# Query projection, scores and choice of experts in four parts of one head pair; two gate units move to VectorE in latent attention

## The chip, the cores and the metric

The kernel runs on the eight cores of one Trainium2 chip, each with its own share of the tokens and no exchange between them. The metric is the device time of the slowest core in microseconds; lower is better. Each core has TensorE (PE, with its weight loads PEld), VectorE (DVE), ScalarE (ACT), GpSimd (POOL), SyncE (SP), and 16 DMA engines that all its queues share.

## What is computed

One layer of a diffusion transformer on 512 latent tokens and 256 context tokens of width 2048: an adaLN modulation, a token mixing from two attentions (neighbourhood and latent attention) with gates and an output projection, and a channel mixing that takes 16 of 16384 experts per head and token. The change touches the start of the channel mixing and where the modulation's last gate (`gt2`) is computed:

```python
mod = (silu(c) @ w_ada + b_ada)                      # 6 sections; the last is gt2
h2 = modulate(rms(x, g_pre_ffn), sh2, sc2)
q = (h2 @ peer_w_query).reshape(t, 8, 2, 128)        # 8 heads, 2 halves of a key
sc = einsum('thpk,hpnk->thpn', q, subkeys)           # 128 scores for each half
v1, i1 = top_k(sc[:, :, 0], 16)
v2, i2 = top_k(sc[:, :, 1], 16)
cand_s = (v1[..., :, None] + v2[..., None, :]).reshape(t, 8, 256)
cand_i = (i1[..., :, None] * 128 + i2[..., None, :]).reshape(t, 8, 256)
top_s, pos = top_k(cand_s, 16)
idx = take_along_axis(cand_i, pos, axis=-1)
gate = softmax(top_s)
out = einsum('thk,thkd->td', gate * gelu(einsum('td,thkd->thk', h2, u[idx])), v[idx])
x = x + gt2 * rms(out, g_post_ffn)
```

## The kernel before

**Tokens and weights.** Each core owns 64 of the latent tokens. Products of its own rows use TensorE in two halves of 64 columns, so one PSUM bank holds 64 tokens twice, with different output columns in the upper and the lower half. Weights are read once, as *units* of 128 x 2048 numbers (1 MB; some are smaller), in the order of the list `UNITS`. SP issues one DMA per unit into a ring `w` of 16384 columns, which is eight full units, with 12 semaphores in turn. Before each issue SP waits until what lay at the place has been used: on `unit_done`, which TensorE raises after each unit, and on `a_used`, which DVE raises after each *fill* (`FREE_AFTER`, a table worked out from the order of the units). SP takes the units strictly in turn, so a wait for one holds all that follow.

**Fills.** The adaLN sections for the second half of the layer are not products on TensorE. DVE takes 1 MB of `w_ada` as a unit called `fill` and adds it, scaled by a column of the conditioning, to one row of sums in `acc` (L681 in `fill`). The first 48 fills make three sections; `GT2_DVE` = 8 more make half of the last section `gt2`. The other half, `GT2_UNITS` = 8 units named `gt2`, is done by TensorE with `gt2_unit` at the very end of the list (L1445). The place of every fill in the order of the weights is set by hand (`fillers(n)`); in the seven steps of latent attention by `ML_FILLERS` (2, 2, 2, 2, 1, the rest, 0). In each step s, DVE does its part of one softmax (L791 to L770) or of an output, and then the fills that stand ahead of the step's following weights (`fill_before`). TensorE does the score products of step s, two `gate` units, the transposition of the probabilities and the values (L1315, L1056, L1335, L1345).

**Order at the end of the list.** `wb` and `wa` (branch projections), 16 units `wo` (output projection), 16 units `wq` (query projection), then `gt2`. `wo` and `wq` are read one after the other as they land.

**Choice of experts, before.** For j in 0, 1: eight units of `wq` make 1024 query columns in bank 6 + j (L1056), four heads. ACT copies them (`q_sb`, L579), TensorE transposes them (L1373), ACT copies (`qT`, L581), TensorE multiplies with the subkeys (L1432), ACT copies the scores (`sc`, L584), and DVE chooses in a chain of small operations that wait for each other by `after()`: `top16` on four groups of 128 scores (MAX8, FIND_INDEX8, MATCH_REPLACE8), sums of the pairs (`cand`), `top16` on two groups of 256, and the expert numbers by comparing with `iota` (L891 to L900), which end in `sel_i`. Each half goes to its own rows of partitions, two heads in each.

**Behind the choice.** TensorE transposes `sel_i` (L1459), but in its own order it has first to take all `gt2` units except the last two; then come these two and the transposition of the expert gates `sel_g`. DVE makes `idx` from it (L906), and POOL issues gathers, 64 of rows of `peer_u` and then 64 of `peer_v` (L332), each up to 1 MB, into 14 slots. The first seven slots lie where nothing is in use by then; the others lie in the ring, so POOL waits for the last `gt2` unit before it uses them. Between the gathers POOL makes one-hots for the placing of the experts (L350). DVE multiplies the `peer_u` rows with h2 and adds up (L1004, the *dots*); TensorE adds up the `peer_v` rows (L1478).

## Time and profile before

| | |
|---|---|
| median of 3 runs | 1095.53 us (1094.52 to 1096.52) |
| the profiled execution, its own time | 1093.65 us |
| its span on the slowest core (core 1) | 1091.8 us |
| spans of the eight cores | 1085.3 to 1091.8 us |
| PE, DVE, ACT, POOL busy on core 1 | 84%, 41%, 18%, 20% of the span |
| DMA | 358.69 MB, 329 GB/s in the mean |

A profile is one execution, taken on all cores; unless a row says otherwise it is of core 1, and its times are microseconds from the start of that core's span. The time of an execution contains some 2 us beside the span. "x8" behind a row is a number of instructions merged into it; a float32 product shows as two instructions. What stands in brackets is how long the engine had been idle and what ended that.

### The profile page before, as it was taken

The numbers are of one execution on the slowest core, as the hardware profiler recorded it, in microseconds if no ns is written. First come the engines' busy times: TensorE is split into PE (matmuls) and PEld (weight loads), VectorE is DVE, ScalarE is ACT, GpSimd is POOL, SyncE is SP. The second block draws the span as 40 slices with busy tenths as digits, with TensorE's granted clock in tenths as the row PEclk, the third lists the DMA queues.
The fourth block names the chain that finished last, engine by engine and source line by source line (L and its number), as shares of the span: only waits on it lengthen the run. The fifth ranks groups of instructions, "written<-read, shape, count | busy, mean of one in ns | idle before, by whom it ended". The sixth has DMA issues, their size and how long they took to land.

```text
span 1091.8 us, 11662 instructions; the slowest of 8 cores (1085.3 to 1091.8 us)
## 1 busy us (share of the span) xinstructions
PE 915.3 (84%) x4402; PEld 446.8 (41%) x4402; DVE 452.8 (41%) x857; ACT 199.3 (18%) x651; POOL 215.6 (20%) x263
## 2 busy tenths in 40 slices
PE   0589999899999999999999767764668888797886
PEld 0234444454444444446575212212336665453333
DVE  4720066553333312322532001565999999500001
ACT  4211112110000000321111101021117883200000
POOL 3000000000000000000000000019967785354420
PEclk9879999999999999999999998976799998899999
DMA  8999999999999999999889999989999999999996
GB/s 270 344 339 338 341 339 337 340 317 330 343 300 337 344 338 326 343 343 329 299 284 339 345 341 336 344 296 324 343 339 323 338 340 330 340 339 335 343 328 235
DMA packets 55671, 358.69 MB, mean 329 GB/s; under 512 B 8906, under 2 KB 9946, under 8 KB 15450
## 3 DMA queue, kind: packets, MB, share of 16 engines
q1 hardware_dynamic: 34560, 236.49, 63.8%
q0 software_dynamic: 18464, 116.22, 31.4%
q10 hardware_dynamic: 2592, 5.25, 1.6%
q8 instruction: 35, 0.57, 0.2%
q14 instruction: 20, 0.16, 0.1%
HBM read 375.44 MB, written 0.52 MB: 344 GB/s over the span
## 4 chain that ended last, share of the span: by engine, by line
PE 50%; DMA 28%; DVE 14%; issue 3%; POOL 2%; ACT 1%; SPq 1%; DVEq 0%; POOLq 0%; ACTq 0%
DVE slot L1004 10%; PE ps L1056 9%; DMA slot<-peer_v,v_idx 8%; PE ps L1144 8%; PE ps L1188 7%; PE ps L1097 5%; DMA w<-wq 4%; DMA w<-wo 4%; PE ps L1478 4%; DMA w<-ckv 3%; DMA x_rest<-x_restT 2%; PE ps L1315 2%; PE ps L1345 2%; DMA w<-ada 2%; DMA w<-va 2%
## 5 line engine op out<-in xcount | busy, mean ns | idle before, releaser
L332 POOL DMA_INDIRECT slot<-peer_u,idx x64 | 66.7, 1043 | 755.9 <-DVE idx L906 722.9
L681 DVE SCALAR_TENSOR_TENSOR acc<-w,c,acc 128x2048 f32<-128x2048 f32 x56 | 131.6, 2350 | 148.2 <-DMA w<-fill 147.0
L1004 DVE SCALAR_TENSOR_TENSOR slot<-slot,ps 128x1024 f32<-128x1024 f32 x128 | 150.8, 1213 | 13.8 <-PE ps L1469 13.6
L1478 PE MATMUL ps<-slot,wz 128*64 128x512 f32 x512 | 119.0, 613 | 21.3 <-DMA slot<-peer_v,v_idx 20.6
L1469 PE MATMUL ps<-h_parts,halves_r 128*128 128x512 f32 x256 | 99.4, 483 | 30.0 <-DVE slot L1004 25.6
L1144 PE MATMUL ps<-x_kv,w 128*128 128x448 f32 x256 | 99.3, 547 | 3.1 <-DMA w<-ka 3.1
L1478 PEld LDWEIGHTS ps<-slot,wz 128*64 128x64 f32 x512 | 56.8, 224 | 82.9 <-DMA slot<-peer_v,v_idx 41.7
L1188 PE MATMUL ps<-w,x_kv 128*128 128x512 f32 x192 | 84.4, 596 | 0.6 <-DMA w<-va 0.6
L1056 PE MATMUL ps<-w,h_own 128*64 128x512 f32 (+1 forms) x384 | 83.8, 579 | 0.0
L332 POOL DMA_INDIRECT slot<-peer_v,v_idx x64 | 63.4, 991 | 78.7 <-PE ps L1478 57.9
L1144 PEld LDWEIGHTS ps<-x_kv,w 128*128 128x128 f32 x256 | 48.8, 193 | 53.2 <-issue 48.6
L1469 PEld LDWEIGHTS ps<-h_parts,halves_r 128*128 128x128 f32 x256 | 43.6, 210 | 62.9 <-DVE slot L1004 58.0
L1035 DVE TENSOR_TENSOR zn<-ps,gate 128x512 f32<-128x512 f32 x2 | 1.4, 691 | 142.1 <-ACT h L652 142.0
L1188 PEld LDWEIGHTS ps<-w,x_kv 128*128 128x128 f32 x192 | 35.8, 190 | 47.4 <-issue 45.3
L1056 PEld LDWEIGHTS ps<-w,h_own 128*64 128x64 f32 x384 | 26.1, 137 | 49.0 <-issue 48.0
L1097 PE MATMUL ps<-w,x_kv 128*128 128x512 f32 x96 | 45.3, 608 | 0.7 <-DMA w<-ckv 0.7
L1056 PE MATMUL ps<-w,yT 128*64 128x512 f32 x128 | 31.0, 604 | 17.7 <-DMA w<-wo 17.7
L606 ACT ACTIVATE spare<-ps,minus 128x128 f32<-128x128 f32 x128 | 45.4, 383 | 1.2 <-PE ps L1516 1.1
L1069 PE MATMUL ps<-w,csilu 128*32 128x256 f32 x512 | 37.1, 439 | 9.6 <-DMA w<-ada 9.2
L360 POOL TENSOR_SCALAR slot_q<-place_c,ab 128x128 f32<-128x128 f32 x64 | 38.6, 616 | 1.9 <-ACT spare L606 0.7
L1056 PE MATMUL ps<-w,h2T 128*64 128x512 f32 x128 | 31.1, 627 | 6.6 <-DMA w<-wq 6.6
L707 DVE TENSOR_TENSOR mod<-ps,vecs 128x8 f32<-128x8 f32 x8 | 1.0, 161 | 75.5 <-PE ps L1079 75.5
(296 smaller groups left out, 1076.3 us busy)
## 6 DMA issues: line engine op xcount, KB each, us to landing
w<-fill SPq DMA_DIRECT2D x56, 1024.0 KB, 12.7
w<-ada SPq DMA_DIRECT2D x32, 1024.0 KB, 21.0
w<-gate SPq DMA_DIRECT2D x32, 1024.0 KB, 11.2
w<-wo SPq DMA_DIRECT2D x16, 1024.0 KB, 22.1
w<-wq SPq DMA_DIRECT2D x16, 1024.0 KB, 22.2
w<-ka SPq DMA_DIRECT2D x8, 1024.0 KB, 10.5
w<-qa SPq DMA_DIRECT2D x8, 1024.0 KB, 14.2
w<-va SPq DMA_DIRECT2D x8, 1024.0 KB, 14.2
```

The lines of the kernel that those rows point to most:

```text
L332: pool.indirect_dma_start(slot[n % SLOTS][:, :], None, a[src], bass.IndirectOffsetOnAxis(ap=rows, axis=0), bounds_check=last_row, oob_is_e ...
L360: last = pool.tensor_scalar(M.slot_q[:, i, :], M.place_c[:, 0:P], M.ab[:, t, 1:2], None, ALU.is_equal)
L606: last = act.activation(M.spare[:, i, :], ps[:, b % 2, P * i:P * i + P], ACT.Relu, bias=M.minus[:, 0:1], accum_out=M.ab[:, 2 * b + i // 2, ...
L681: dve.scalar_tensor_tensor(M.acc[:, section, :], M.w[:, PLACE[n]:PLACE[n] + SIZE["fill"]], M.c1[:, k:k + 1], M.acc[:, section, :], ALU.mul ...
L1004: dve.scalar_tensor_tensor(rows, rows, 1.0, psf[:, 512 * b:512 * b + 1024], ALU.mult, ALU.mult, accum_out=M.dots[:, t, j:j + 1]).then_inc( ...
L1056: t = pe.matmul(ps[half(h), bank, 0:width], xT[:, k0 + k, :], w[:, k, h, :], start=first and k == 0, stop=last and k == n - 1)
L1069: t = pe.matmul(ps[32 * q:32 * q + 32, 7, 0:256], M.csilu[:, 2 * k:2 * k + 32], w[:, kk, 256 * q:256 * q + 256], start=(k == 0), stop=(k = ...
L1097: pe.matmul(ps[:, c, :], whole_chunk(c, k), w[:, i, :], start=(k == 0), stop=(k == KD - 1))
L1144: t = pe.matmul(ps[:, K_BANKS[b % 2], 0:NKV], w[:, k, :], M.x_kv[:, k, :], start=(k == 0), stop=(k == KD - 1))
L1188: pe.matmul(ps[:, 1 + c, :], M.x_kv[:, k, P * c:P * c + P], w[:, k - k0, :], start=(k == 0), stop=(k == KD - 1))
L1469: last = pe.matmul(ps[:, 4 + 2 * (n % BC_SLOTS) + h, :], M.halves_r[:, t:t + 1].to_broadcast([P, P]), M.h2_parts[:, 2 * j + h, :], start=T ...
L1478: last = pe.matmul(ps[half(h), j, :], M.wz[:, :, TILES[n]], slot[(OWN + n) % SLOTS][:, at:at + 512], start=(n == 0), stop=(n == OWN - 1))
```

## The change

It has two parts.

**Four parts of one head pair.** The loop over two halves becomes one over `CHOICE_PARTS` = 4. The query weights are stored in another order on the host: unit 4 j + i now holds four blocks of 128 input rows for 2 x 256 columns, the queries of one head pair, where it held two blocks for 2 x 512 columns. Four units make a part, by `query_unit`. The copies, the transposes, the score products and the DVE chain each take half as much and come twice as often.

```diff
+CHOICE_PARTS = 4
+Q_BANKS = (6, 7, 6, 7)
...
-            for j in range(2):
-                act.wait_ge(unit_done, done("wq", 8 * j + 7))
-                act.activation(M.q_sb[:, j, :], ps[:, 6 + j, :], ACT.Copy).then_inc(q_ok, 1)
+            for j in range(CHOICE_PARTS):
+                part, cols = slice(2 * j, 2 * j + 2), slice(256 * (j % 2), 256 * (j % 2) + 256)
+                act.wait_ge(unit_done, done("wq", 4 * j + 3))
...
-            for j in range(2):
+            for j in range(CHOICE_PARTS):
                 dve.wait_ge(sc_ok, j + 1)
-                top16(M.topv, M.topi, M.sc[:, 4 * j:4 * j + 4, :], M.cand2, 4)
+                top16(M.topv, M.topi, M.sc[:, 2 * j:2 * j + 2, :], M.cand2, 2)
...
-                top16(M.tv, M.tpos, M.cand, M.cand3, 2)
+                top16(M.tv, M.tpos, M.cand, M.cand3, 1)
...
-                for q in range(2):
-                    did(dve.tensor_tensor(M.eq[:, q], M.tabf[:, q].unsqueeze(3).to_broadcast([P, 2, 16, 16]),
+                did(dve.tensor_tensor(M.eq[:, :, :, :], M.tabf[:, :, :].unsqueeze(3).to_broadcast([P, 2, 16, 16]),
...
+            def query_unit(j, i):
+
+                w = w_ready("wq", 4 * j + i).rearrange("p (k h n) -> p k h n", h=2, n=256)
+                for k in range(4):
+                    for h in range(2):
+                        t = pe.matmul(ps[half(h), Q_BANKS[j], 0:256], M.h2T[:, 4 * i + k, :], w[:, k, h, :],
+                                      start=(i == 0 and k == 0), stop=(i == 3 and k == 3))
+                t.then_inc(unit_done, 1)
...
-            for j in range(2):
-                for i in range(8):
-                    pe.wait_ge(h2T_ok, i // 4 + 1)
-                    rows(6 + j, "wq", 8 * j + i, M.h2T, 2 * i, i == 0, i == 7)
+            for j in range(CHOICE_PARTS):
+                at = 256 * (j % 2)
+                for i in range(4):
+                    pe.wait_ge(h2T_ok, i // 2 + 1)
+                    query_unit(j, i)
```

**Two gate units to VectorE.** Two of the `gt2` units become fills, one more in each of the first two steps of latent attention. The bytes read are the same.

```diff
-GT2_DVE = 8
+GT2_DVE = 10
 GT2_UNITS = KD - GT2_DVE
...
-ML_FILLERS = (2, 2, 2, 2, 1, FILL, 0)
+ML_FILLERS = (3, 3, 2, 2, 1, FILL, 0)
```

On TensorE, around the end of a block of query products, this stood there before. `w,h2T` is a query product, `ident,q_sb` the transposition of the queries, `subk,qT` the scores; here are the last unit of the first eight and the first unit of the next:

```order
L1056 MATMUL ps<-w,h2T 64x512 [waits w_loaded8,h2T_ready]
L1056 MATMUL ps<-w,h2T 64x512 x3
L1373 MATMUL ps<-ident,q_sb 128x128 [waits roots,query_copied]
L1373 MATMUL ps<-ident,q_sb 128x128 x3
L1432 MATMUL ps<-subk,qT 64x128 [waits queryT_ready]
L1432 MATMUL ps<-subk,qT 64x128 x7
L1056 MATMUL ps<-w,h2T 64x512 [waits w_loaded9,h2T_ready]
```

And now, at the end of the first four units:

```order
L1424 MATMUL ps<-w,h2T 64x256 [waits w_loaded6,h2T_ready]
L1424 MATMUL ps<-w,h2T 64x256 x7
L1437 MATMUL ps<-ident,q_sb 128x128 [waits roots,query_copied]
L1437 MATMUL ps<-ident,q_sb 128x128
L1442 MATMUL ps<-subk,qT 64x128 [waits queryT_ready]
L1442 MATMUL ps<-subk,qT 64x128 x3
L1424 MATMUL ps<-w,h2T 64x256 [waits w_loaded7,h2T_ready]
```

A unit is eight products of 256 columns where it was four of 512; two transposes and four score products follow it where there were four and eight, and this stands there four times where it was twice.

On TensorE behind the last query products, `acc,ones` adds up the fills and `w,c_57` are the `gt2` units, one for each wait (the row "x3" behind each is left out); before:

```order
L1440 MATMUL ps<-acc,ones 1x512 x3
L1445 MATMUL ps<-w,c_57 1x512 [waits w_loaded5]
L1445 MATMUL ps<-w,c_57 1x512 [waits w_loaded6]
L1445 MATMUL ps<-w,c_57 1x512 [waits w_loaded7]
L1445 MATMUL ps<-w,c_57 1x512 [waits w_loaded8]
L1445 MATMUL ps<-w,c_57 1x512 [waits w_loaded9]
L1445 MATMUL ps<-w,c_57 1x512 [waits w_loaded10]
L1459 MATMUL ps<-ident,sel_i 64x64 [waits choice_ready]
L1445 MATMUL ps<-w,c_57 1x512 [waits w_loaded11]
L1445 MATMUL ps<-w,c_57 1x512 [waits w_loaded0]
L1459 MATMUL ps<-ident,sel_g 64x64 [waits expert_rows_ready,choice_ready]
```

and now:

```order
L1450 MATMUL ps<-acc,ones 1x512 x3
L1455 MATMUL ps<-w,c_57 1x512 [waits w_loaded7]
L1455 MATMUL ps<-w,c_57 1x512 [waits w_loaded8]
L1455 MATMUL ps<-w,c_57 1x512 [waits w_loaded9]
L1455 MATMUL ps<-w,c_57 1x512 [waits w_loaded10]
L1469 MATMUL ps<-ident,sel_i 64x64 [waits choice_ready]
L1455 MATMUL ps<-w,c_57 1x512 [waits w_loaded11]
L1455 MATMUL ps<-w,c_57 1x512 [waits w_loaded0]
L1469 MATMUL ps<-ident,sel_g 64x64 [waits expert_rows_ready,choice_ready]
```

Four units instead of six stand ahead of the transposition of the choice `sel_i`; two remain ahead of that of the gates `sel_g`.

On DVE in the first two steps of latent attention, `nraw` and `nmax` are the maximum of a row of scores, `rinv` and `ml_p` the division by the sum, and `acc<-w,c_57,acc` is a fill; before:

```order
L770 TENSOR_SCALAR ml_p<-ml_p,rinv 128x768
L681 SCALAR_TENSOR_TENSOR acc<-w,c_57,acc 128x2048 x2
L791 TENSOR_REDUCE nraw<-ps 128x1
L794 TENSOR_SCALAR nmax<-nraw 128x1
L768 RECIPROCAL rinv<-rsum 128x1
```

and now:

```order
L774 TENSOR_SCALAR ml_p<-ml_p,rinv 128x768
L685 SCALAR_TENSOR_TENSOR acc<-w,c_57,acc 128x2048 x3
L795 TENSOR_REDUCE nraw<-ps 128x1
L798 TENSOR_SCALAR nmax<-nraw 128x1
L772 RECIPROCAL rinv<-rsum 128x1
```

Three fills instead of two stand ahead of the next maximum, in each of these two steps. On SP the weights of these steps stand in the same order, with three fills between `gate` 25 and `gate` 26 and three between `gate` 27 and `gate` 28, and six `gt2` units at the end instead of eight.

## Rows read from the trace of the kernel before

**Rows 1.** The chain of waits, in order of time: start, length, what.
```profile
661.36 23.00 DMA w<-wq
...
686.46 22.31 DMA w<-wq
708.90 1.95 PE ps L1056 x8
```
**Rows 2.** Windows: stretch, length, busy PE, PEld, DVE, ACT, POOL, clock, DMA share, GB/s.
```profile
542.00:546.00 4.00, 4.00 (x13) 1.94 (x12) 3.71 (x2) 0.00 (x0) 0.00 (x0) 1.00 0.06 16
...
559.00:564.00 5.00, 5.00 (x30) 2.48 (x29) 4.84 (x3) 0.68 (x1) 0.00 (x0) 1.00 0.06 23
...
600.00:730.00 130.00, 89.76 (x432) 28.09 (x428) 36.47 (x130) 14.95 (x33) 0.00 (x0) 0.94 1.00 344
730.00:735.00 5.00, 4.39 (x24) 0.60 (x22) 1.94 (x12) 0.00 (x0) 2.74 (x3) 0.50 0.18 34
...
745.00:930.00 185.00, 139.12 (x861) 91.42 (x861) 169.67 (x415) 92.09 (x427) 140.09 (x186) 0.90 0.99 335
930.00:1084.00 154.00, 127.72 (x542) 62.35 (x542) 13.56 (x29) 5.55 (x16) 55.80 (x57) 0.97 0.98 333
```
**Rows 3.** The timeline from the last scores to the gathers, all engines.
```profile
714.71 0.87 DVE L859 MAX8 topv<-sc 128x8 f32<-128x128 f32 x4 [9.51 <-ACT sc L584]
...
720.81 1.04 PE L1445 MATMUL ps<-w,c 128*1 128x512 f32 x8 [1.39 <-DMA w<-gt]
...
727.28 1.88 PE L1445 MATMUL ps<-w,c 128*1 128x512 f32 x8 [1.86 <-DMA w<-gt]
...
729.50 0.19 DVE L900 SCALAR_TENSOR_TENSOR sel_i<-pick 128x32 f32<-128x32 f32 x1
729.80 0.48 PE L1459 MATMUL ps<-ident,sel_i 64*64 64x64 f32 x4 [0.64 <-DVEq L903]
730.21 3.92 PE L1445 MATMUL ps<-w,c 128*1 128x512 f32 x16
...
731.72 1.05 POOL L332 DMA_INDIRECT slot<-peer_u,idx  x1 [722.90 <-DVE idx L906]
...
749.99 1.08 POOL L332 DMA_INDIRECT slot<-peer_u,idx  x1 [0.16 <-issue]
```
**Rows 4.** The timeline at the start of the query product and of the first choice.
```profile
669.37 0.66 ACT L572 ACTIVATE h2T<-ps 128x256 f32<-128x256 f32 x2 [2.72 <-PE ps L1373]
...
690.23 0.87 DVE L859 MAX8 topv<-sc 128x8 f32<-128x128 f32 x4 [22.07 <-ACT sc L584]
```
**Rows 5.** The timeline of DVE in the first steps of latent attention.
```profile
511.36 4.80 DVE L681 SCALAR_TENSOR_TENSOR acc<-w,c,acc 128x2048 f32<-128x2048 f32 x2
519.24 0.96 DVE L791 TENSOR_REDUCE nraw<-ps 128x1 f32<-128x768 f32 x1 [3.08 <-PE ps L1316]
...
522.17 4.80 DVE L681 SCALAR_TENSOR_TENSOR acc<-w,c,acc 128x2048 f32<-128x2048 f32 x2
530.66 0.96 DVE L791 TENSOR_REDUCE nraw<-ps 128x1 f32<-128x768 f32 x1 [3.69 <-PE ps L1316]
```
**Rows 6.** SP's issues of `gate` 28 and 29, their landings, and TensorE's use.
```profile
L317 SPq DMA_DIRECT2D w<-gate x2: 328/328/328, 510.3 to 512.0; - x2
...
DMA to landing us min/median/max: 8.5/9.0/9.4
...
530.56 3.65 PE L1056 MATMUL ps<-w,h_own 128*64 128x512 f32 x16
```
**Rows 7.** The windows view of core 4 (span 1089.6 us), latent attention.
```profile
540.00:566.00 26.00, 26.00 (x158) 17.15 (x157) 12.76 (x11) 3.10 (x5) 0.00 (x0) 1.00 0.81 259
```
**Rows 8.** The windows view of core 0 and of core 1, the same stretch.
```profile
725.00:730.00 5.00, 3.62 (x22) 0.34 (x20) 2.63 (x14) 0.00 (x0) 2.95 (x3) 0.69 0.45 143
...
725.00:730.00 5.00, 2.51 (x16) 0.30 (x12) 4.52 (x10) 0.66 (x3) 0.00 (x0) 0.50 0.98 393
```

More of the change, by code:

```diff
@@ L588, in _ @@
                 act.activation(M.h2_parts[:, q, :], ps[:, WIDE_BANKS[q], :], ACT.Copy).then_inc(h2_hi_ok, 1)
-            act.wait_ge(te_ok, 2)
+            act.wait_ge(te_ok, CHOICE_PARTS)
             act.activation(M.tex[:, :, :], M.te[:, :, :], ACT.Exp).then_inc(tex_ok, 1)
@@ L893, in _ @@
                 after()
-                for q in range(2):
-                    did(dve.tensor_tensor(M.eqk[:, q], M.eq[:, q],
-                                          M.topf[:, 2 * q:2 * q + 2, :].unsqueeze(2).to_broadcast([P, 2, 16, 16]), ALU.mult))
+                did(dve.tensor_tensor(M.eqk[:, :, :, :], M.eq[:, :, :, :],
+                                      M.topf[:, :, :].unsqueeze(2).to_broadcast([P, 2, 16, 16]), ALU.mult))
                 after()
-                did(dve.tensor_reduce(M.pick[:, :, :, :], M.eqk[:, :, :, :, :], AX.X, ALU.add))
+                did(dve.tensor_reduce(M.pick[:, :, :], M.eqk[:, :, :, :], AX.X, ALU.add))
@@ L1413, in h2_on_both_halves @@
             def h2_on_both_halves():
-                pe.wait_ge(sc_ok, 1)
+                pe.wait_ge(sc_ok, 2)
                 for q in range(4):
@@ L1418, in h2_on_both_halves @@
                     pe.matmul(ps[:, WIDE_BANKS[q], :], M.halves[h, :], M.h2[h, q // 2, :], start=True, stop=True).then_inc(h2_wide, 1)
-            pe.wait_ge(subk_ld, 16)
-            for j in range(2):
-                for i in range(8):
-                    pe.wait_ge(h2T_ok, i // 4 + 1)
-                    rows(6 + j, "wq", 8 * j + i, M.h2T, 2 * i, i == 0, i == 7)
+            def query_unit(j, i):
[5 more added lines that the diff above has]
+                t.then_inc(unit_done, 1)
+            pe.wait_ge(subk_ld, 16)
+            for j in range(CHOICE_PARTS):
[3 more added lines that the diff above has]
+                    query_unit(j, i)
                 pe.wait_ge(q_ok, j + 1)
                 pe.wait_ge(root_ok, 3)
-                transposed(M.q_sb, j, 2 + j, pq_t)
+                for c in range(2):
+                    t = pe.transpose(ps[:, 2 + j // 2, at + P * c:at + P * c + P], M.q_sb[:, 2 * j + c, :], M.ident[:, :])
+                t.then_inc(pq_t, 1)
                 pe.wait_ge(qT_ok, j + 1)
-                for c in range(4):
+                for c in range(2):
                     for h in range(2):
-                        head = 4 * j + 2 * (c // 2) + h
-                        t = pe.matmul(ps[half(h), j, P * c:P * c + P], M.qT[:, 4 * j + c, half(h)], M.subk[:, 2 * head + c % 2, :],
+                        t = pe.matmul(ps[half(h), j // 2, at + P * c:at + P * c + P], M.qT[:, 2 * j + c, half(h)], M.subk[:, 4 * j + 2 * h + c, :],
                                       start=True, stop=True)
```

38 lines of the change are left out of this document (19 added, 19 removed).

## The prediction, made before the change was measured

> **What bounds the kernel now.** I read the chain of waits first. Up to the choice of experts it consists of transfers of weights: unit 7 of `wq` is issued at 661.36 and lands 23.00 us later, unit 15, the last, is issued at 686.46 and lands 22.31 us later, at 708.77 [rows 1]. The reader should see that TensorE has only 1.95 us of work behind such a landing. The windows say the same: the DMA share is 1.00 from 600 to 730 us, and 0.98 to 0.99 from 745 to 1084 us [rows 2]. The DMA engines stand still in three places of core 1, the slowest: 542 to 546 (share 0.06), 559 to 564 (0.06) and 730 to 735 us (0.18, 34 GB/s) [rows 2]. As the bytes do not change, this kernel ends earlier by as much standing time as is removed, and by hardly anything else.
>
> The third place is explained by the timeline. The last query unit is multiplied until 710.85 [rows 1]; DVE starts on the scores at 714.71; its last step starts at 729.50; TensorE transposes the choice at 729.80, and the first gather is issued at 731.72 [rows 3]. Meanwhile the eight `gt2` units, queued behind `wq`, have run out: the stream of weights ends near 730.2 (share 0.18 over the 5 us window is 0.9 us of work, part of it before 731). The first rows move at about 735.1, 3.4 us behind their issue. So the choice of experts decides when the gather stream starts, and everything behind it follows at the pace of the DMA engines.
>
> **Part 1: the choice in four parts.** Before, one half of the choice takes DVE from 714.71 to 729.69, 14.98 us; the other half began at 690.23, and DVE waited 9.51 us between them [rows 3, 4]. Now a part is one head pair, so each operation has half the instances or half the elements, at unchanged length of the chain (15 steps that wait for each other). Halving all of it gives 7.49 us, the lower bound; halving nothing gives 14.98, the upper. The fixed share of a step is bounded by the smallest one, 0.19 us for 32 elements [rows 3], about 0.16 without the elements; half of it is not saved in 15 steps: 0.08 x 15 = 1.2 us. I take 7.5 + 1.1 = 8.6 us, nearest to the lower end because most steps are long: four MAX8 are 0.87 us, 0.22 each.
>
> The lead-in shrinks too. From the end of the last product (710.85) to DVE's start is 3.86 us: three copies of 512 columns, four transposes, sixteen rows of products for scores. With half of each: a copy of 256 columns is half of 0.66 us [rows 4] plus a little, 0.36 instead of 0.60, which saves 0.7; transposes and scores save 0.3 and 0.5. That leaves 2.4 us, and DVE starts at 713.2. The product of the last unit itself, now eight products of 256 columns instead of four of 512, has the same columns; I charge 0.1 us at most.
>
> Does DVE find itself free at 713.2? The parts follow every four units, 12.2 us of transfer at 3.05 us a unit (1.05 MB at 344 GB/s [rows 2]). TensorE can start the query product at 670.0, when the first half of h2T is copied [rows 4], with units waiting; at 3.65 us for two units [rows 6] four take 7.3 us, so part 0 reaches DVE near 679.7 and ends near 688.3; part 1, held by the landing of unit 7 at 684.36 [rows 1], runs 688.8 to 697.4; part 2, 12.2 us behind it, 701.0 to 709.6. All are clear of the next. TensorE stands for 1.9 us in each part while the copies and transposes go back and forth; the units that pile up are worked off at 1.8 us each against 3.05 arriving. So the last part ends at 713.2 + 8.6 = 721.8, against 729.69.
>
> One more condition: TensorE's order puts all but two `gt2` units ahead of the transposition of the choice. That was six, the sixth worked on from 727.28 for 1.88 us [rows 3]. Now it is four, and the fourth is through at 720.81 + 1.04 = 721.85 [rows 3]. With six ahead the choice would wait until 729. The two conditions meet within 0.1 us. The transposition starts at 721.95 instead of 729.80, so the first gather is issued at 723.9 instead of 731.7: **7.85 us earlier**. The `gt2` stream also ends 6.1 us earlier, at 724.1, and rows flow from 727.2; 3.1 us of the gap stay.
>
> What is queued behind: on POOL seven gathers, then 16 one-hots, then the next gathers at 749.99 [rows 3]. All of it waits for the choice alone and moves by 7.85; seven gathers are 21.5 us of transfer, so the queue stays fed. The expert gates are different: their transposition is behind the last two `gt2` units, so it moves only from 734.1 (730.21 + 3.92) to 729.2, when the sixth unit is through, 4.9 us [rows 3]. DVE starts its dots 4.9 us earlier, but the next ones wait for POOL's one-hots, which moved by 7.85, so the lag is lost there.
>
> **Part 2: two units into latent attention.** The bytes stay the same: two units, 6.1 us of transfer, now stand ahead of `gate` 26 and `gate` 28. On DVE each is one more accumulation of 2.40 us (two are 4.80) behind a softmax: the third in the first step ends at 511.36 + 7.20 = 518.56, before the scores at 519.24; in the second at 522.17 + 7.20 = 529.37, before 530.66 [rows 5]. The cover is TensorE's score products and leaves 0.7 and 1.3 us; without it each would cost 2.4. On the queue, `gate` 28 and 29 have two more transfers ahead of them and now reuse places that fills held: they land at 518.8 and 521.4 today (issued 510.3 and 512.0, 9.0 us each) and would land 6 us later, by 527.5, while TensorE takes them at 530.56 and 532.4 [rows 6]: 4 to 5 us spare.
>
> Whether the 6.1 us are hidden depends on the standing time behind them. On core 1 the two stretches give 4 x 0.94 + 5 x 0.94 = 8.5 us [rows 2]; what ends the second one is a place that a fill of the fourth step frees on DVE, and DVE's order there is unchanged, so nothing behind it arrives later: cost 0. On other cores it is shorter: core 4 has a share of 0.81 over 26 us, 4.9 us of standing time [rows 7]. There 1.2 us are not hidden. The slowest core is at 0, its followers near 1: I charge 0.5 us. The bounds are 0 and 6.1.
>
> By the Trainium skill's HBM Reference (Specifications), the two cores of a pair share a bandwidth, and one alone runs above its share. The trace agrees: while core 0 moved 143 GB/s, core 1 moved 393 [rows 8]. Then standing time on one core is partly used by its neighbour, and filling it returns less: (2 x 344 - 393) / 344, 0.86 of it. Of core 4's 4.9 us 4.2 would be there to fill, its rest would be 1.9 us instead of 1.2, the charge about 1 us instead of 0.5 and the time 1088.6.
>
> **Sum.** -7.85 + 0.5 = -7.4 us, rounded. The profiled execution took 1093.65 us (span 1091.8); that gives 1086.3. The median of the runs is 1.9 us above it, which gives **1088.1 us**; with part length 8 to 9.5 us and a charge of 0 to 1.9 us, this case runs from 1086 to 1090.
>
> **Rivals.**
> (A) The added units are not hidden. They come ahead of `gate` 26 and 28, on one queue; if releases by DVE's fills hold the queue, the standing time cannot be used. For it: the 4 to 5 us spare; against it: 8.5 us on core 1. Up to 6.1 us go: gain 1.8 to 5, up to 1093.7.
> (B) The gates set the start. From 745 to 930 us DVE is busy 169.67 of 185 us [rows 2]. If its dots, not the DMA engines, carry the end, the 4.9 us of the gates is the gain: 1090.6. Against it: a DMA share of 0.99 there and 0.98 behind.
> (C) Slower: the parts do not shrink. The four parts form one chain on DVE, beginning at 679.7. With part length p it ends at 679.7 + 4p; from p = 12.5 us this is later than 729.7. At p = 14.98 it ends at 739.6, 9.9 us late: 1105. It would need steps of nearly fixed cost.
> The Trainium skill's VectorE: DVE Perf Modes (The TRN2 errata) speaks for this: each instruction with a source in SBUF pays a fixed latency, so many small tiles pay it many times. The trace agrees only in part: four MAX8 of 128 columns take 0.87 us together [rows 3], and a part has two of them, so the time falls with the count, and only the steps whose elements are halved keep a fixed share. By the rule at full price C's 1105 us follows, by the row 1088.1.
> (D) The change does not do what it says: another wait than the choice holds the first gather, or the end; gain below 2.2 us, 1093.3 to 1095.5.
> (E) More: the gap closes wholly, as far as the end of `gt2` allows: 4.9 + 6.1 = 11 us, 1084.5.
>
> **Chances.** Forecast 0.63; A 0.13 (0.05 of it under 2.2 us); B 0.08; C 0.04; D 0.08 (0.01 of it slower); E 0.04. About 0.2%, 2.2 us, is what a measurement of this kernel can tell from no change. Faster by more: 0.63 + 0.08 + 0.08 + 0.04 = 0.83. Within: 0.05 + 0.07 = 0.12. Slower: 0.04 + 0.01 = 0.05. Range: forecast, B and the better half of A, up to the end of A: 1085.5 to 1093.5, which leaves out C, most of D and E.
>
> **What would show it.** Right: four groups of DVE work of 8 to 9 us, each with idle time before it; the fourth starts 2.4 us behind the last query product; the first gather 13 us behind that product instead of 20.9; a DMA gap near 3 us before it; share near 1.0 in 542 to 546; the last query unit landing at 709 plus or minus 1. Wrong: TensorE waiting for `gate` 28; DVE parts back to back; the first gather behind a `gt2` unit; standing time in the gather stream.

## The result, and the profile after

| | before | after |
|---|---|---|
| median | 1095.63 us (10 runs) | 1086.34 us (9 runs) |
| ratio after / before | | 0.9918, 95% interval 0.9905 to 0.9931 |
| the profiled execution, its own time | 1093.65 us | 1084.63 us |
| its span (core 1, again the slowest) | 1091.8 us | 1082.8 us |
| spans of the eight cores | 1085.3 to 1091.8 us | 1075.7 to 1082.8 us |

The kernel is 9.0 us faster (0.82%, interval 7.6 to 10.4 us); the forecast was 1088.1 us, 7.4 us faster. One of the 9 executions after (1188.06 us), and some of the executions of most kernels below, were slow ones in which the chip granted some cores a lower clock, and they are left out of every ratio and comparison.

The chain of waits of the kernel after, in order of time: start, length, what. It answers to [rows 1] and the first rows of [rows 3].

```profile
687.37 20.30 DMA w<-wq
707.80 1.96 PE ps L1424 x16
709.79 0.40 ACT q_sb L582
710.23 0.45 PE ps L1437 x2
710.70 0.39 ACT qT L585
711.14 0.68 PE ps L1442 x8
711.84 0.39 ACT sc L588
```

The last query unit still ends with its transfer, and TensorE has 1.96 us behind it, to 709.75. Between that and DVE lie three copies, a pair of transposes and the scores, each with some 0.02 to 0.11 us until the next engine starts: 2.58 us, where it was 3.86.

The timeline of DVE of the kernel after, first and last operation of each part of the choice; in brackets the idle time ahead and what ended it:

```profile
680.89 0.49 DVE L863 MAX8 topv<-sc 128x8 f32<-128x128 f32 x2 [13.51 <-ACT sc L588]
...
689.35 0.17 DVE L900 SCALAR_TENSOR_TENSOR sel_i<-pick 128x16 f32<-128x16 f32 x1
689.92 0.49 DVE L863 MAX8 topv<-sc 128x8 f32<-128x128 f32 x2 [0.39 <-ACT sc L588]
...
700.17 0.49 DVE L863 MAX8 topv<-sc 128x8 f32<-128x128 f32 x2 [1.61 <-ACT sc L588]
...
712.33 0.49 DVE L863 MAX8 topv<-sc 128x8 f32<-128x128 f32 x2 [3.52 <-ACT sc L588]
...
720.79 0.17 DVE L900 SCALAR_TENSOR_TENSOR sel_i<-pick 128x16 f32<-128x16 f32 x1
```

Four groups of 8.63 us, each with idle time before it, though the second with 0.39 us only. The rest of the way, in the timeline of all engines of the kernel after, answering to [rows 3]:

```profile
719.72 1.04 PE L1455 MATMUL ps<-w,c 128*1 128x512 f32 x8 [1.67 <-DMA w<-gt]
721.08 0.48 PE L1469 MATMUL ps<-ident,sel_i 64*64 64x64 f32 x4 [0.32 <-DVEq L902]
...
722.87 1.89 PE L1455 MATMUL ps<-w,c 128*1 128x512 f32 x8 [1.31 <-DMA w<-gt]
722.99 1.05 POOL L334 DMA_INDIRECT slot<-peer_u,idx  x1 [714.17 <-DVE idx L905]
...
734.16 1.22 DVE L1003 SCALAR_TENSOR_TENSOR slot<-slot,ps 128x1024 f32<-128x1024 f32 x1
...
741.44 1.09 POOL L334 DMA_INDIRECT slot<-peer_u,idx  x1 [0.16 <-issue]
```

The fourth gate unit is through at 720.76, the choice at 720.96, and the transposition starts at 721.08. The first gather comes at 722.99, 13.24 us behind the last query product, where it was 20.87 (710.85 to 731.72). POOL's next gathers moved from 749.99 to 741.44.

The windows of core 1 of the kernel after: stretch, length, busy PE, PEld, DVE, ACT, POOL, clock, DMA share, GB/s. The first two stretches are those of [rows 2]; the others follow the stages, which lie earlier now.

```profile
542.00:546.00 4.00, 4.00 (x14) 1.96 (x12) 3.46 (x2) 0.00 (x0) 0.00 (x0) 1.00 0.97 326
559.00:564.00 5.00, 5.00 (x33) 2.71 (x30) 4.58 (x2) 0.81 (x1) 0.00 (x0) 1.00 0.73 233
600.00:722.00 122.00, 87.20 (x542) 37.70 (x538) 40.62 (x148) 15.98 (x39) 0.00 (x0) 0.95 1.00 343
722.00:727.00 5.00, 3.58 (x16) 0.21 (x16) 1.16 (x9) 0.00 (x0) 3.20 (x4) 0.50 0.69 241
727.00:735.00 8.00, 3.22 (x18) 2.06 (x15) 7.24 (x23) 0.00 (x0) 7.06 (x10) 0.50 0.99 331
735.00:920.00 185.00, 141.02 (x860) 92.17 (x857) 170.49 (x417) 92.39 (x427) 140.92 (x187) 0.86 0.99 336
920.00:1074.00 154.00, 130.17 (x547) 64.92 (x546) 15.37 (x34) 5.73 (x16) 56.33 (x57) 0.94 0.98 333
```

The 4 us that stood at a share of 0.06 are full (0.97), the next 5 at 0.73 instead of 0.06, and ahead of the gathers 5 x 0.31 = 1.6 us stand still, where it was 5 x 0.82 = 4.1 in the stretch from 730 to 735 alone. The stream of gathers goes on at 0.98 to 0.99 as before.

What the two parts are worth is seen best in stages. The table is worked out from the records of all eight cores of a profile, as means over the cores. "Second" and "third" are the profiles of the repetitions below. Stage 1 runs from 500 us to the issue of `wv` 2 (latent attention, about 560), stage 2 to the end of the last query product, stage 3 to the eighth gather, stage 4 to the end; "stands" is the stage's length less the time of its DMA packets over 16 engines.

| length / stands, us | stage 1 | stage 2 | stage 3 | stage 4 |
|---|---|---|---|---|
| before | 59.8 / 5.1 | 149.3 / 2.2 | 39.3 / 3.8 | 340.6 / 12.1 |
| before, second profile | 62.4 / 5.1 | 149.6 / 2.3 | 39.3 / 3.6 | 341.6 / 11.2 |
| after | 58.7 / 0.9 | 148.8 / 1.4 | 31.9 / 1.9 | 340.7 / 12.1 |
| after, second | 59.2 / 0.3 | 150.0 / 0.9 | 32.0 / 2.3 | 341.4 / 11.3 |
| after, third | 59.8 / 1.0 | 149.7 / 1.5 | 31.8 / 2.1 | 340.1 / 11.1 |

Stage 3 is 7.4 us shorter in each, and the standing time of stage 1 is nearly gone. The length of stage 1 needs care, as it begins at a fixed time and not at a fixed unit: by 500 us the transfers of a core had brought 166.5 and 165.5 MB in the two profiles before, and 167.0, 166.6 and 166.7 MB in the three after. Nothing that the change touches lies ahead of that mark; 1 MB there is some 3 us in the stages behind it. The standing time does not have this fault. From 500 us on it is 23.1 and 22.1 us before (22.6 in the mean) and 16.3, 14.8 and 15.7 us after (15.6), so 7.0 us less: 4.4 of it in stage 1, 1.0 in stage 2, 1.6 in stage 3.

### The profile page after: what moved, and what is told of

It is laid out like the page before. It is cut to its first block, busy times and chain, and to the rows that moved or that the text cites. A ratio compares the mean times of both kernels' runs of the same rounds, so it can differ in the third digit from the quotient of the medians.

```text
span 1082.8 us, 11916 instructions; the slowest of 8 cores (1075.7 to 1082.8 us)
## 1 busy us (share of the span) xinstructions
PE 916.8 (85%) x4514; PEld 459.6 (42%) x4514; DVE 460.9 (43%) x875; ACT 200.1 (18%) x657; POOL 215.7 (20%) x263
## 4 chain that ended last, share of the span: by engine, by line
PE 51%; DMA 26%; DVE 13%; issue 4%; POOL 4%; ACT 1%; SPq 1%; DVEq 0%; POOLq 0%; ACTq 0%
DVE slot L1003 9%; PE ps L1055 8%; DMA slot<-peer_v,v_idx 8%; PE ps L1143 8%; PE ps L1187 6%; PE ps L1096 6%; DMA w<-wo 4%; DMA w<-va 3%; POOL slot L334 3%; PE ps L1314 2%; DMA x_rest<-x_restT 2%; PE ps L1344 2%; DMA w<-ckv 2%; DMA w<-wq 2%; PE ps L1479 2%
## 5 line engine op out<-in xcount | busy, mean ns | idle before, releaser
L685 DVE SCALAR_TENSOR_TENSOR acc<-w,c,acc 128x2048 f32<-128x2048 f32 x58 | 136.3, 2350 | 147.6 <-DMA w<-fill 146.2
L1488 PE MATMUL ps<-slot,wz 128*64 128x512 f32 x512 | 118.9, 613 | 19.9 <-DMA slot<-peer_v,v_idx 19.2
L1479 PE MATMUL ps<-h_parts,halves_r 128*128 128x512 f32 x256 | 102.4, 497 | 27.7 <-DVE slot L1003 23.7
L1479 PEld LDWEIGHTS ps<-h_parts,halves_r 128*128 128x128 f32 x256 | 45.6, 218 | 60.3 <-DVE slot L1003 55.4
L1055 PE MATMUL ps<-w,yT 128*64 128x512 f32 x128 | 31.0, 604 | 17.5 <-DMA w<-wo 17.5
L1424 PE MATMUL ps<-w,h2T 128*64 128x256 f32 x256 | 31.1, 398 | 3.6 <-DMA w<-wq 3.6
## 6 DMA issues: line engine op xcount, KB each, us to landing
w<-gate SPq DMA_DIRECT2D x32, 1024.0 KB, 12.2
w<-ka SPq DMA_DIRECT2D x8, 1024.0 KB, 12.1
w<-qa SPq DMA_DIRECT2D x8, 1024.0 KB, 15.6
```

What stands on the lines that cost most here:

```text
L685: dve.scalar_tensor_tensor(M.acc[:, section, :], M.w[:, PLACE[n]:PLACE[n] + SIZE["fill"]], M.c1[:, k:k + 1], M.acc[:, section, :], ALU.mul ...
L1055: t = pe.matmul(ps[half(h), bank, 0:width], xT[:, k0 + k, :], w[:, k, h, :], start=first and k == 0, stop=last and k == n - 1)
L1479: last = pe.matmul(ps[:, 4 + 2 * (n % BC_SLOTS) + h, :], M.halves_r[:, t:t + 1].to_broadcast([P, P]), M.h2_parts[:, 2 * j + h, :], start=T ...
L1488: last = pe.matmul(ps[half(h), j, :], M.wz[:, :, TILES[n]], slot[(OWN + n) % SLOTS][:, at:at + 512], start=(n == 0), stop=(n == OWN - 1))
```

## The experiments

A level is given as the ratio to the kernel before on the same chip and as us of it. Where a kernel is set against the changed one on another chip, it is by these levels, and the text says so.

**The changed kernel twice more**, as level for those beside it (no edit).

> The changed kernel once more, unaltered, as the level for the three beside it. My theory from the stages of the first profiles (7.4 us less between the last query product and the eighth gather, and the transfers moved into latent attention for nothing): 7.4 to 9 us below before. Rival (the first comparison was lucky by its spread): 5 us or less below before.

Measured: 0.9924 (0.9896 to 0.9952), 8.3 us below before. And, on another chip:

> The changed kernel unaltered, as the level on the chip of the two beside it: 7.4 to 9 us below before.

Measured: 0.9911 (0.9898 to 0.9924), 9.7 us below. The three comparisons give 9.0, 8.3 and 9.7 us: the size of the first was no accident.

**Four parts alone.**

```diff
-GT2_DVE = 10
+GT2_DVE = 8
...
-ML_FILLERS = (3, 3, 2, 2, 1, FILL, 0)
+ML_FILLERS = (2, 2, 2, 2, 1, FILL, 0)
```

> The four parts alone; the two gate units stay on TensorE, so six units stand ahead of the transposition of the choice again. My theory (the first gather sets the time, and it starts behind the later of two things: the fourth part on DVE and the last gate unit ahead of the transposition): DVE ends its fourth part near 721, but the sixth unit is through near 729, so the first gather is issued at 731.0 to 731.6 against 731.7, and the time is 0 to 1 us below before. Rival (the parts themselves bring the gain, wherever TensorE stands): the gather near 723 and 4 us or more below before.

Measured: 0.9982 (0.997 to 0.9994), 2.0 us below before. The timeline of all engines, core 3 (the slowest):

```profile
722.33 0.17 DVE L900 SCALAR_TENSOR_TENSOR sel_i<-pick 128x16 f32<-128x16 f32 x1
...
727.27 1.89 PE L1455 MATMUL ps<-w,c 128*1 128x512 f32 x8 [1.57 <-DMA w<-gt]
729.09 0.48 PE L1469 MATMUL ps<-ident,sel_i 64*64 64x64 f32 x4
...
731.00 1.05 POOL L334 DMA_INDIRECT slot<-peer_u,idx  x1 [722.18 <-DVE idx L905]
```

The choice is ready at 722.5 and lies there for 6.6 us, until TensorE has the sixth gate unit behind it. Four parts alone bring nothing that the order of TensorE does not let through; the mechanism holds. The size is above my 0 to 1 us, with an interval of 0.7 to 3.3: in the mean of the cores the sixth unit is through 0.9 us before the old choice was (first gather 19.9 us behind the last query product instead of 20.9), and stage 3 is 38.4 us, 0.9 shorter. The rest is spread over the other stages in amounts by which two profiles of one kernel differ too.

**Two units alone**, in the kernel before.

```diff
-GT2_DVE = 8
+GT2_DVE = 10
...
-ML_FILLERS = (2, 2, 2, 2, 1, FILL, 0)
+ML_FILLERS = (3, 3, 2, 2, 1, FILL, 0)
```

> The kernel before with the two gate units as fills in latent attention, and the choice in two halves. My theory: the transfers are hidden in the standing time of 542 to 566, the choice is as late as before (first gather near 731.7), the stream of weights ends 6.1 us earlier, so the standing time ahead of the gathers grows from some 4.5 to some 10.5 us; time within 1 us of before. Rival A of the prediction (the added units are not hidden): 2 to 6 us slower than before. Rival (the units bring the gain by themselves): 2 us or more faster.

Measured: only two executions can be compared, 1094.97 and 1095.61 us, against a mean of 1096.06 for before: no interval, but neither is 2 us away. The windows of core 1:

```profile
720.00:725.00 5.00, 2.00 (x20) 0.13 (x12) 4.83 (x23) 0.00 (x0) 0.00 (x0) 1.00 0.95 377
725.00:730.00 5.00, 0.00 (x0) 0.00 (x0) 4.79 (x15) 0.65 (x3) 0.00 (x0) 0.60 0.10 41
730.00:735.00 5.00, 3.69 (x20) 0.69 (x20) 2.71 (x12) 0.00 (x0) 1.51 (x2) 0.50 0.00 0
735.00:740.00 5.00, 1.85 (x12) 0.96 (x8) 4.16 (x12) 0.00 (x0) 3.92 (x5) 0.84 0.86 254
```

The DMA engines stand for 4.5 + 5 + some 0.7 us ahead of the gathers (stage 3: 39.3 us long, 9.7 of it standing), while in stage 1 only 0.5 us stand. The standing time was carried from one place to the other and nothing was gained: the two units are worth something only with an earlier choice. Rival A put the loss at 2 to 6 us; neither the two executions nor the stages (stage 1 60.3 us long) show one. As a time this rests on two executions; the whole change and the places of standing time say the same.

**Four parts, and the transposition of the choice behind four of eight gate units.**

```diff
-            for i in range(GT2_UNITS - 2):
+            for i in range(GT2_UNITS - 4):
                 gt2_unit(i)
...
-                    gt2_unit(GT2_UNITS - 2)
-                    gt2_unit(GT2_UNITS - 1)
+                    for i in range(GT2_UNITS - 4, GT2_UNITS):
+                        gt2_unit(i)
```

(and `GT2_DVE` = 8, fills 2, 2 as before.)

> The four parts, with the two gate units left on TensorE, and the transposition of the choice placed behind four of the eight units instead of six. My theory: the first gather is issued near 723, as with the whole change, but the weights run until 730, so only the standing time ahead of the gathers goes, 4.5 us on core 1 (1.5 to 5.3 on the others): 4 to 5 us faster than before, half of the whole change. Rival (the start of the gathers counts whatever stands in the queue): 7.7 us or more faster.

Measured: 0.9951 (0.9932 to 0.997), 5.4 us below before. On core 0, the slowest, the first gather comes 13.7 us behind the last query product, and the window from the choice to the running gathers reads

```profile
710.00:745.00 35.00, 19.68 (x116) 5.36 (x116) 16.46 (x67) 5.37 (x11) 19.18 (x26) 0.66 1.00 340
```

A share of 1.00 through the whole passage. Of what stood still in stage 3, 3.8 us in the mean of the cores, 0.2 is left. Stage 3 is 32.0 us long, as with the whole change, but stage 4 is 345.9, some 5 us longer: the two units that still stand in the queue are read among the gathers now. So a gather that starts some 7 us earlier gains what it finds standing, and the rest comes back behind it. The 5.4 us are above my 4 to 5, with an interval (3.3 to 7.5) that holds them and leaves the rival's 7.7 just outside. By the levels of the two chips the whole change brings 3.6 us more.

**The two units three steps later.**

```diff
-ML_FILLERS = (3, 3, 2, 2, 1, FILL, 0)
+ML_FILLERS = (2, 2, 2, 2, 1, FILL, 0)
```

(`GT2_DVE` stays at 10, so `FILL` takes two more in the sixth step.)

> The whole change, but the two added fills are read three steps later, behind the standing time of latent attention instead of ahead of it (ahead of wv 2). My theory (a transfer is free only where the DMA engines would stand still): the standing time near 542 and 559 comes back, 5 to 6 us of it, and the time is 5 to 6 us above that of the whole change, 3 to 4 us below before. Rival (where the units are read does not matter): the time of the whole change, 9 us below before.

Measured: 0.9982 (0.9968 to 0.9995), 2.0 us below before. Against the whole change on another chip, 9.0 below, that is 7.0 us above it, where I had 5 to 6, and 2.0 below before where I had 3 to 4; the interval (0.5 to 3.5) does not tell these apart. The windows of core 1, the first of the two stretches:

```profile
542.00:546.00 4.00, 4.00 (x13) 2.03 (x12) 3.53 (x2) 0.00 (x0) 0.00 (x0) 1.00 0.13 29
```

The standing time is back (a share of 0.13), though the fills and bytes of the whole change are all there: stages 1 and 2 stand for 7.9 and 0.6 us, 8.5 together where it was 7.4 before and 1.2 to 2.5 after. They are 62.0 and 151.8 us long, 5.1 us more together than in the mean of the three profiles of the changed kernel. The first gather is 13.6 us behind the last query product, so the choice is as early as after. Only the place of the two units differs, and it carries the whole difference.

**The last part of the choice longer.**

```diff
-                top16(M.topv, M.topi, M.sc[:, 2 * j:2 * j + 2, :], M.cand2, 2)
+                for again in range(1 + (j == CHOICE_PARTS - 1)):
+                    top16(M.topv, M.topi, M.sc[:, 2 * j:2 * j + 2, :], M.cand2, 2)
```

> The changed kernel; in the fourth part of the choice alone DVE does the first search for 16 scores twice, some 2.9 us more. My theory (the end of the fourth part sets the first gather, one for one): first gather 2.9 us later, 15.9 to 16.2 us behind the last query product instead of 13.24, standing time ahead of the gathers 2.9 us longer, time 2.9 us above the changed kernel (2 to 3.5). Rival B of the prediction (the dots on DVE set the pace behind it, the start of the gathers does not): under 1 us.

Measured: 0.9939 (0.9913 to 0.9966), 1.6 us above the changed kernel beside it. On core 1 the first search starts at 714.23 and its repetition at 717.10, 2.87 us later, and the first gather is issued at 727.76, 16.10 us behind the last query product (13.24 + 2.86). The row of the gather itself moves one for one; in the mean of the cores stage 3 is 2.5 us longer than beside it, and it stands for 4.8 us instead of 2.3. The time follows by 1.6 us, below my 2 to 3.5, and each of the two ratios has an interval of some 3 us to either side: it does not tell 1.6 from 2.9, nor from nothing, and does not exclude rival B by itself.

**All four parts longer** (`for again in range(3)`), which brings rival C's case about.

> The changed kernel; in all four parts DVE does the first search three times, so that a part is 8.6 + 2 x 2.9 = 14.4 us, close to the 14.98 us at which rival C of the prediction puts it (parts that do not shrink). My theory: from 10.5 us a part the parts stand back to back from 680.9 on, so the choice ends at 680.9 + 4 x 14.4 = 738.5 instead of 720.96, 17.5 us later, and the time is 17.5 us above the changed kernel, some 8.5 us above before (6 to 10). Rival (only the last part counts, the others have room): 5.8 us above the changed kernel and still below before.

Measured: 1.0069 (1.0043 to 1.0094), 7.6 us above before, 15.9 above the changed kernel. The timeline of DVE of core 0, the slowest, the first search of each part:

```profile
681.25 0.49 DVE L863 MAX8 topv<-sc 128x8 f32<-128x128 f32 x2 [13.24 <-ACT sc L588]
...
695.66 0.49 DVE L863 MAX8 topv<-sc 128x8 f32<-128x128 f32 x2
...
710.07 0.49 DVE L863 MAX8 topv<-sc 128x8 f32<-128x128 f32 x2
...
724.48 0.49 DVE L863 MAX8 topv<-sc 128x8 f32<-128x128 f32 x2
```

Parts of 14.41 us, back to back with no idle time in brackets behind the first, and the gather at 740.88, 29.79 us behind the last query product instead of 13.24: 16.55 more. I had 17.5 because I took core 1's spacing: there 28.9 us lie between the first part and the last query product, here 29.8. Rival C is a true mechanism; only its condition is not met at 8.63 us. The parts are at 82% of the 10.5 us from which they would stand back to back ((712.33 - 680.89) / 3).

**The dots later.**

```diff
+            for t in range(GROUP * 4):
+                did(dve.tensor_scalar(M.oh1[:, t, :], M.place_c[:, 0:P], M.e12[:, 0, t:t + 1], None, ALU.is_equal))
+            after()
             for g in range(4):
                 row_one_hots(g)
```

> The changed kernel; ahead of the first dots DVE makes its first 16 one-hots twice, so the dots begin 3.4 us later while the gathers are issued as early as before. My theory (behind the choice the pace is that of the DMA engines, and the dots wait for rows and one-hots anyway): time within 1 us of the changed kernel. Rival B of the prediction (the gates' side and the dots set the pace): 3.4 us above it.

Measured: 0.992 (0.9893 to 0.9947), against 0.9924 for the changed kernel beside it. The timeline of DVE of core 5, the slowest:

```profile
732.49 3.80 DVE L995 TENSOR_SCALAR oh<-place_c,e 128x128 bf16<-128x128 f32 x16
736.33 3.47 DVE L936 TENSOR_SCALAR oh<-place_c,e 128x128 bf16<-128x128 f32 x16
739.83 1.22 DVE L1006 SCALAR_TENSOR_TENSOR slot<-slot,ps 128x1024 f32<-128x1024 f32 x1
```

The first dots begin 15.2 us behind the first gather (724.59) instead of 11.2, and the time does not notice: the five executions of each kernel have the same mean to 0.1 us (1088.63 and 1088.66), where rival B wants 3.4 more. DVE is busy for 172.70 of 185 us there and still has room: what is lost at its start is made up. This is what speaks against rival B.

**Four units instead of two moved.**

```diff
-GT2_DVE = 10
+GT2_DVE = 12
...
-ML_FILLERS = (3, 3, 2, 2, 1, FILL, 0)
+ML_FILLERS = (3, 3, 3, 3, 1, FILL, 0)
```

> The changed kernel with two more gate units in latent attention, one more in its third and fourth step (twelve fills of the last section, four units on TensorE). My theory (a transfer is free only where the DMA engines would stand still): latent attention has some 1.3 us of standing time left, so 4.8 of the 6.1 us are not hidden there, while the standing time ahead of the gathers grows by 6.1 us, from 2 to 8: 4 to 6 us slower than the changed kernel. Rival (fewer units ahead of the gathers are better as such): as fast or faster.

Measured: 0.997 (0.9958 to 0.9983), 3.3 us below before and 6.5 above the changed kernel beside it. The windows of core 5, the slowest:

```profile
540.00:566.00 26.00, 25.49 (x158) 16.85 (x157) 16.40 (x12) 3.10 (x5) 0.00 (x0) 1.00 0.97 338
715.00:735.00 20.00, 12.20 (x77) 3.49 (x73) 13.84 (x54) 5.22 (x11) 4.51 (x5) 0.76 0.57 204
```

Latent attention was full with two units; the next two lengthen stages 1 and 2 (62.7 and 151.7 us, 5.7 more together than the changed kernel's in the mean), and stage 3 stands for 7.8 us. The 6.5 us are slightly above my 4 to 6. Of none, two and four units, two fit the standing time that there was; one and three were not tried.

**A shorter choice.**

```diff
+            did(dve.tensor_copy(M.iota_b[:, :], M.iota[:, :]))
...
+                last = j == CHOICE_PARTS - 1
+                dve.wait_ge(sc_mm if last else sc_ok, j + 1)
+                top16(M.topv, M.topi, ps[:, 1, 256:512].rearrange("p (c n) -> p c n", n=P) if last else M.sc[:, 2 * j:2 * j + 2, :], M.cand2, 2)
...
-            for i in range(GT2_UNITS - 2):
+            for i in range(GT2_UNITS - 3):
```

(`topf`, `tabf`, `eq`, `eqk` and a copy of `iota` are bf16.)

> The changed kernel with a shorter last part: DVE searches the last scores where TensorE left them, without ScalarE's copy; the expert numbers are found with bf16 tiles (whole numbers up to 127); and the transposition of the choice stands behind three gate units instead of four. My theory: the copy with its hand-over is 0.49 us of the 2.58; the three operations of 512 elements take 0.69 us each in the changed kernel and 0.4 to 0.69 in bf16, so the fourth part is 7.8 to 8.6 us; the first gather comes 11.9 to 12.8 us behind the last query product instead of 13.24, and half to all of the 1.9 us of standing time there goes: 0.5 to 1.3 us faster than the changed kernel, which the rounds can hardly tell. Rival (reading the scores from PSUM costs more than the copy saved): the part starts 0.5 us earlier and ends no earlier.

Measured: 0.9915 (0.9896 to 0.9934) against 0.9911 for the changed kernel beside it: the same. The timeline of DVE of core 6, the slowest:

```profile
714.94 0.50 DVE L864 MAX8 topv<-ps 128x8 f32<-128x128 f32 x2 [3.56 <-PE ps L1445]
...
721.26 0.69 DVE L895 TENSOR_TENSOR eq<-tabf,iota_b 128x512 bf16<-128x512 bf16 x1
721.99 0.42 DVE L898 TENSOR_TENSOR eqk<-eq,topf 128x512 bf16<-128x512 bf16 x1
722.45 0.69 DVE L901 TENSOR_REDUCE pick<-eqk 128x32 f32<-128x512 bf16 x1
```

The last query product ended at 712.78, so the lead-in is 2.16 us instead of 2.58, and the first gather (725.22) comes 12.44 us behind that product instead of 13.24. Stage 3 is 31.0 us, 0.8 shorter than beside it. The gain stands in the rows; in the time, where I had 0.5 to 1.3 us, it is not shown. Only one of the three operations in bf16 became faster.

**The kernel before once more.**

> The kernel before once more, unaltered, for a second profile of it. The three comparisons of the changed kernel give 8.3 to 9.7 us, the forecast was 7.4, and the stages of the profiles account for 7.4 us between the last query product and the eighth gather. My theory (the rest is the spread of single executions): ratio to the kernel before 1.000, 39.3 us from the last query product to the eighth gather again, and the other stages within 1 us of the first profile. Rival (the first profile of before was short in another stage, where the change saves a further 1 to 2 us): that stage comes out 1 to 2 us longer in this profile.

Measured: 1.0004 (0.9989 to 1.0019). Stage 3 is 39.3 us again, but stage 1 came out 2.6 us longer than in the first profile, with the same standing time (5.1 us), so my theory of 1 us missed there. The transfers of stage 1 were not slower: they took 57.3 us for 19.3 MB, and 54.7 us for 18.3 MB in the first. This execution was 1.0 MB behind at the mark of 500 us and made it up in stage 1. So the length of stage 1 is uncertain by more than the us that I was looking for. Over all that lies behind 500 us the transfers took 570.8 us here and 565.9 us in the first profile; the kernel before also took longer on this chip as a whole (1099.5 us in the mean against 1094.9 to 1097.6 on the chips of the other experiments).

## Why the prediction was right, and where its steps were off

**What bounds the kernel: right.** Kernels with the same bytes move the time as the standing time moves, whichever engine causes it. The standing time is that from 500 us on, in the mean of the cores; before has 22.6 us:

| kernel | stands, us | against before | time against before |
|---|---|---|---|
| units alone | 22.9 | +0.3 | about -1 (two executions) |
| parts alone | 21.8 | -0.8 | -2.0 |
| units late | 21.9 | -0.7 | -2.0 |
| four units | 21.8 | -0.8 | -3.3 |
| parts and order | 19.5 | -3.1 | -5.4 |
| last part longer | 17.8 | -4.8 | -6.7 |
| dots later | 15.0 | -7.6 | -8.8 |
| shorter choice | 15.2 | -7.4 | -9.3 |
| the change, three profiles | 15.6 | -7.0 | -9.0, -8.3, -9.7 |
| all parts longer | 31.2 | +8.6 | +7.6 |

Among themselves the kernels follow it within 2 us over a range of 16. But each is 1 to 2.5 us faster against the kernel before than its standing time says; that part is open, and it is about the size of the forecast's error.

**The length of a part: right.** 8.63 us against 8.6. The halving of most steps held: MAX8 still costs 0.22 to 0.25 a group, and `eq`, `eqk` and `pick` 0.69 us each against 1.29, 1.29 and 1.22 before.

**The lead-in: 0.2 us too short.** 2.58 us against 2.4. Half the work saved 33 to 39% of the time in each of its three terms, not half: the copies 0.66 us (three of 0.60 became three of 0.38; I had 0.7), the transposes 0.66 - 0.44 = 0.22 (0.3), the scores 1.09 - 0.66 = 0.43 (0.5). That is the whole error in the first gather: 7.63 us earlier against the last query product, not 7.85. (By the clock of the trace it is 8.7 us earlier, 722.99 against 731.72, because this execution was ahead of the other; see the end.)

**When the parts begin: one step wrong, without cost.** I had part 1 wait for the landing of a query unit at 684.36. In fact TensorE was behind: the timeline of PE after has

```profile
669.35 9.02 PE L1424 MATMUL ps<-w,h2T 128*64 128x256 f32 x64
...
680.26 7.08 PE L1424 MATMUL ps<-w,h2T 128*64 128x256 f32 x64
```

so that four units took 9.02 us first, not 7.3, then 7.08 without any wait for weights. The windows of the same core say why:

```profile
669.00:671.00 2.00, 2.00 (x10) 1.06 (x11) 0.00 (x0) 1.11 (x4) 0.00 (x0) 0.50 1.04 381
...
675.00:678.00 3.00, 3.00 (x32) 2.01 (x28) 0.00 (x0) 0.00 (x0) 0.00 (x0) 1.00 0.99 328
```

TensorE had been busy for 2.13 of the 4 us ahead of them, the granted clock was 0.50 at the start of the query product, the lower of its two levels, and was back at 1.00 only some 4 us into it. I had taken 3.65 us for two units from latent attention, where it is granted in full, and the kernel before shows the same 0.50 from 669 to 673. The parts began at 680.89, 689.92, 700.17 and 712.33 (I had 679.7, 688.8, 701.0, 713.2). From the real start rival C's decision point, where the four parts end as late as the choice did before, is (729.7 - 680.9) / 4 = 12.2 us instead of 12.5.

**Four gate units ahead of the choice: right.** The fourth is through at 720.76, the choice at 720.96; with six it lies for 6.6 us (four parts alone).

**The gap ahead of the gathers: level off, difference right.** I had 4.9 us before and 3.1 after. Core 1 shows 1.6 us after, and the mean over the cores fell from 3.8 and 3.6 to 1.9, 2.3 and 2.1, by some 1.6; my difference was 1.8. I put the end of the `gt2` stream 6.1 us earlier by its units and let the rows flow 3.4 us behind the gather's issue. On core 1 the share is 0.89 in the us from 723, 0.22, 0.64 and 0.73 in the next three, and 0.99 from 727: transfers move again some 2 to 3 us behind the issue at 722.99. The end of the stream, near 724.2, is 14.4 us behind the last query product where my 730.2 was 19.3, so 4.9 us earlier and not 6.1.

**The charge for the moved units: about right by standing time, not seen in the lengths.** I charged 0.5 us. On DVE the third fill of each step ends 0.62 and 1.23 us before the next maximum (I had 0.7 and 1.3). The timeline of all engines after, second step:

```profile
521.92 7.26 DVE L685 SCALAR_TENSOR_TENSOR acc<-w,c,acc 128x2048 f32<-128x2048 f32 x3
...
530.30 3.65 PE L1055 MATMUL ps<-w,h_own 128*64 128x512 f32 x16
530.41 0.96 DVE L795 TENSOR_REDUCE nraw<-ps 128x1 f32<-128x768 f32 x1 [1.23 <-PE ps L1315]
```

TensorE took `gate` 28 at 530.30 with no wait for it. Of the 6.1 us of transfers the standing time of stage 1 took up 4.4 in the mean of the cores and that of stage 2 another 1.0, a term that the sum did not have; 0.7 us are left. On core 1 stage 1 stood for 6.9 us and then for 0.7, so there it took up all; on core 4 it stood for 4.4 and then 0.6. The length of stage 1, 58.7 to 59.8 us against 59.8 and 62.4, shows no charge at all, but it carries the lead of up to 1.5 MB that these executions had at 500 us.

**The pair of cores: the rates as said, the charge open.** The kernel with longer parts has a longer stretch in which a core stands than [rows 8]. The windows of core 2 and, behind them, of core 3 there:

```profile
738.00:740.00 2.00, 1.40 (x12) 0.54 (x16) 1.28 (x8) 0.00 (x0) 0.00 (x0) 0.50 0.00 0
780.00:800.00 20.00, 13.19 (x59) 7.79 (x59) 19.82 (x46) 3.39 (x7) 18.80 (x27) 0.56 0.99 340
```

```profile
738.00:740.00 2.00, 0.00 (x0) 0.00 (x0) 2.00 (x4) 0.00 (x0) 1.46 (x3) 0.50 1.02 406
780.00:800.00 20.00, 14.16 (x64) 7.69 (x62) 19.86 (x46) 3.39 (x7) 18.84 (x28) 0.61 0.98 338
```

In a stretch in which core 2 moves nothing core 3 has 406 GB/s; with both at work they have 340 and 338. The Trainium skill's HBM Reference (Specifications) says that the two cores of a pair share a bandwidth and that one alone measures well above its share. These rows agree, with a reservation that holds for [rows 8] too: the times of each core count from the start of its own span, and no row shows that the two spans start together. The 1 us that I derived from it as a charge cannot be told from the 0.5, or from the 0.7 us above.

**The end: the gates' side loses nothing, as predicted, but its own term was too small.** The dots begin at 734.16 instead of 741.58, 7.4 us earlier, of which 1.1 us is the lead of this execution at the last query product; that leaves 6.3 us, where I had 4.9. The transposition of the gates moved from 734.06 to 727.12, 5.8 us without the lead. And 3.4 us more ahead of the dots cost nothing. The last query unit's product ended at 709.75, so the unit landed near 707.7, outside my 709 plus or minus 1: on core 1 this execution was 1.9 us ahead of the other at the first score product of the neighbourhood attention already, long before anything that the change touches.

**The rest.** The forecast falls short by 1.6 us of 9.0 in the first comparison, just outside its interval (7.6 to 10.4). Standing time accounts for 7.0 us, close to the 7.4 of the forecast; some 2 us of the 9.0 are in no term of mine. In the mean the three profiles after are 9.6 us shorter than the two before from 500 us on: 7.0 of it is standing time, and 2.5 is time that the transfers took, of which two profiles of the kernel before differ by 4.9. Three comparisons give 9.0, 8.3 and 9.7 us, so the 2 us are hardly chance, but no run shows where they come from. My range of 1086 to 1090 for this case was also wider than its own terms: without any charge they give some 1087.6, and a shorter part would have had to wait for the fourth gate unit. So the 1086.34 lies in that range only because it was drawn too wide below.

## What to carry to other kernels

Where the DMA engines are full almost everywhere, read a change by the standing time that it fills: an earlier start is worth what stands ahead of it, and a transfer moved away is free only into a place that stands. Two edits that each bring 2 us or nothing can be worth 9 together, because one carries work away from the end of a queue and the other starts the next queue early enough to use it. If a result is made in parts that follow a stream, compare the part's length with the spacing of its inputs (8.6 against 10.5 us here) before counting on the last part alone; beyond it every us of a part counts four times here. And where a stage is cut out of a trace, let it begin at a unit of work and not at a time, or two executions of one kernel will seem to differ in it.

## What the runs showed of the hardware

- In bf16 a product of two tiles of 512 elements, one of them spread over a dimension, took 0.42 us instead of 0.69; the comparison of the same size with both operands spread, and the reduction of 512 elements to 32, stayed at 0.69.
- DVE's search for the eight largest takes as long from PSUM as from SBUF: 0.50 against 0.49 us for two groups of 128.
- A `gt2` unit takes TensorE 1.04 us while the clock is granted in full and 1.89 where the windows show 0.50, the lower of its two levels (722 to 727). It fell after units with waits of 0.6 to 2.3 us between them: the mean clock is 0.72 from 724 to 726 us in the kernel before and 0.75 from 720 to 722 in the kernel after, 1.00 ahead of these and 0.50 behind.
